# A change to the state-only turns of an RWKV-7 layer kernel: masked products, inverse additions, transposes and state products in another order

### Which function is being tuned?

```python
def step(s, inp):
    r_t, w_t, k_t, v_t, kk_t, a_t = inp
    sa = jnp.einsum('bhvk,bhk->bhv', s, -kk_t)
    s = (s * w_t[:, :, None, :]
         + sa[..., None] * (kk_t * a_t)[:, :, None, :]
         + v_t[..., None] * k_t[:, :, None, :])
    return s, jnp.einsum('bhvk,bhk->bhv', s, r_t)
```

### Which lines change?

In the state-only turns `be` is made right after the normalised keys, straight from ScalarE's tanh (`(tanh + 1) * kn`, then times -0.5 and the decay), so that ScalarE's halving copy of `ic` goes in all turns. Alpha is computed between the two steps of `be`. VectorE's three additions that finish the last turn's inverse (`tt`) come after these, at the start of the next turn, and in the order 2, 0, 1. TensorE runs the masked products of the first two pairs of heads first, the transposes of the values after them, and the transposes of `be` behind two of the three transposes of `tt16`. The copy of `u` from PSUM goes from ScalarE to VectorE. The state products move from between the transposes of `tt16` into level 0 of the inverse, and VectorE's state addition from level 0 to level 1. In the full turns the inverse additions stay at the end of the turn ahead, in the new order. The diff, without the lists of semaphores and the like copy of `ic` in phase A:

```diff
@@ -708,6 +706,7 @@
 
         levels = lambda n: range(6) if n == P else range(2)
         joins = lambda l: l == 5
+        INVERSE_ORDER = (2, 0, 1)
         correction = lambda g, n: bank(pC, g, n) if g < 2 else bank(pB, 1, n)
         NL = 6
         lix = lambda t, l, g: (t * NL + l) * 3 + g
@@ -957,13 +956,15 @@
                     act.activation(cut(ket[:, u], n), halves(key_bank(t), n), ACT.Copy).then_inc(S["kets"], 1)
                     if q >= 0 and full(t):
                         take(q, n2, 0, "x", "xs")
-                    act.wait_ge(S["bet"], done(t))
-                    act.activation(cut(bet[:, u], n), halves(pC, n), ACT.Copy).then_inc(S["bets"], 1)
-                    if q >= 0:
-                        take(q, n2, 1, "u", "us")
+                    if full(t):
+                        keep_rows(t, u, n)
+                        if q >= 0:
+                            take(q, n2, 1, "u", "us")
                     if outputs:
                         squares(q, n2)
                     for g in range(3):
+                        if g == 2 and not full(t):
+                            keep_rows(t, u, n)
                         act.wait_ge(S["t2"], done(3 * t + g))
                         act.activation(t16[0:n, 4 * g:4 * g + 4, 0:n], bank16(g, n), ACT.Copy).then_inc(S["t2s"], 1)
                     for l in levels(n):
@@ -993,6 +994,10 @@
                     finish(q, n2, pC)
                 act.drain().then_inc(turn["act"], 1)
 
+            def keep_rows(t, u, n):
+                act.wait_ge(S["bet"], done(t))
+                act.activation(cut(bet[:, u], n), halves(pC, n), ACT.Copy).then_inc(S["bets"], 1)
+
             def exponentials(t):
                 n, u = size(t), t % 2
                 wd = n + 1
@@ -1035,8 +1040,6 @@
                 for b in range(RB):
                     ins = act.activation(km[:, b, 0:n], ic[:, b, 0:n], ACT.Identity, scale=hka[:, b:b + 1], bias=cka[:, b:b + 1])
                 ins.then_inc(S["f"], 1)
-                act.wait_ge(S["f"], done(t))
-                act.activation(ic[:, :, 0:n], ic[:, :, 0:n], ACT.Copy, scale=0.5, bias=0.5).then_inc(S["ic"], 1)
                 exponentials(t)
 
             def take(q, n2, i, made, kept):
@@ -1080,16 +1083,19 @@
                     if full(t):
                         dve.wait_ge(S["tg"], done(fx(t)))
                         dve.tensor_scalar(sg[:, u, 0:n], sg[:, u, 0:n], 0.5, 0.5, ALU.mult, ALU.add).then_inc(S["sgm"], 1)
+                    dve.wait_ge(S["kn"], done(t))
+                    dve.wait_ge(S["tha"], done(t))
+                    dve.scalar_tensor_tensor(be[:, :, 0:n], ic[:, :, 0:n], 1.0, kn[:, :, 0:n], ALU.add, ALU.mult).then_inc(S["bt"], 1)
                     dve.wait_ge(S["ep"], done(t))
+                    dve.tensor_tensor(tok(ar[:, u, :, 0], n), tok(kn, n), seg(ep[:, u], n, 0), ALU.mult).then_inc(S["al"], 1)
+                    dve.wait_ge(S["bt"], done(t))
+                    dve.wait_ge(S["em"], done(t))
+                    dve.scalar_tensor_tensor(tok(be, n), tok(be, n), -0.5, seg(em[:, u], n, 1), ALU.mult, ALU.mult).then_inc(S["be"], 1)
                     if full(t):
                         dve.tensor_tensor(tok(ar[:, u, :, 1], n), tok(fm[:, 0:RB], n), seg(ep[:, u], n, 1), ALU.mult).then_inc(S["re"], 1)
-                    dve.wait_ge(S["kn"], done(t))
-                    dve.wait_ge(S["ic"], done(t))
-                    dve.scalar_tensor_tensor(be[:, :, 0:n], ic[:, :, 0:n], -1.0, kn[:, :, 0:n], ALU.mult, ALU.mult).then_inc(S["bt"], 1)
-                    dve.wait_ge(S["bt"], done(t))
-                    dve.wait_ge(S["em"], done(t))
-                    dve.tensor_tensor(tok(be, n), tok(be, n), seg(em[:, u], n, 1), ALU.mult).then_inc(S["be"], 1)
-                    dve.tensor_tensor(tok(ar[:, u, :, 0], n), tok(kn, n), seg(ep[:, u], n, 0), ALU.mult).then_inc(S["al"], 1)
+                    elif two:
+                        for g in INVERSE_ORDER:
+                            inverse(q, g, n2)
                 if t == 0:
                     dve.wait_ge(S["m3z"], done(0))
                 if t == 1:
@@ -1128,6 +1134,9 @@
                     norm_var(q, n2)
                 if outputs and n:
                     take_state(q, u2, n2)
+                if n and two and not full(t):
+                    dve.wait_ge(S["u"], done(q))
+                    dve.tensor_copy(xu[0:n2, 1].rearrange("p (b c d) -> p c b d", c=2, d=HD), of_heads(pD, n2)).then_inc(S["us"], 1)
                 if n:
                     if full(t):
                         dve.wait_ge(S["bonus"], done(fx(t)))
@@ -1147,7 +1156,7 @@
                             dve.wait_ge(S["tpt"], done(lix(t, l, g)))
                             src, dst = transposed(t, l, g, n)
                             dve.tensor_copy(dst, src).then_inc(S["ttd"], 1)
-                        if l == 0 and two and not outputs:
+                        if l == (0 if full(t) else 1) and two and not outputs:
                             take_state(q, u2, n2)
                         if outputs:
                             meanwhile(q, n2, l, n)
@@ -1165,12 +1174,11 @@
                         if g == 0 and t < NT and not early(t):
                             head(t + 1)
                             inverse_norms(t + 1)
-                    for g in range(3):
-                        hs = slice(4 * g, 4 * g + 4)
-                        if g == 0 and t < NT:
-                            unit_keys(t + 1)
-                        dve.wait_ge(S["nt"], done(3 * t + g))
-                        dve.tensor_tensor(tt[0:n, u, hs, 0:n], tt16[0:n, hs, 0:n], correction(g, n), ALU.add).then_inc(S["ttf"], 1)
+                    if t < NT:
+                        unit_keys(t + 1)
+                    if full(t + 1):
+                        for g in INVERSE_ORDER:
+                            inverse(t, g, n)
                 else:
                     dve.wait_ge(S["rs"], done(fx(q)))
                     dve.wait_ge(S["ow"], done(0))
@@ -1182,6 +1190,12 @@
                     take_state(q, u2, n2)
                     finish(q, n2, pC)
                 dve.drain().then_inc(turn["dve"], 1)
+
+            def inverse(t, g, n):
+
+                hs = slice(4 * g, 4 * g + 4)
+                dve.wait_ge(S["nt"], done(3 * t + g))
+                dve.tensor_tensor(tt[0:n, t % 2, hs, 0:n], tt16[0:n, hs, 0:n], correction(g, n), ALU.add).then_inc(S["ttf"], 1)
 
             def head(t):
                 n = size(t)
@@ -1299,33 +1313,23 @@
                     pe.wait_ge(S["kn"], done(t))
                     from_state(pD, u2, 0, n2)
                     inner(u2, range(0, 6) if full(t) else range(H), n2)
-                if n:
-                    pe.wait_ge(S["ttf"], done(3 * t - 1))
-                    pe.wait_ge(f_in, landed(t))
-                    turn6(lambda b: blk(pC, b, P, P, n), lambda b: fm[:, 2 * RB + b, 0:n], n, "vt", True)
-                if n:
+                if n and full(t):
+                    values(t, n)
                     pe.wait_ge(S["rr"], done(3 * t - 1))
                     pe.wait_ge(S["ke"], done(t))
-                    if full(t):
-                        turn6(lambda b: blk(pB, b, P, P, n), lambda b: ke[:, b, 0:n], n, "ket", True)
-                if two and n and full(t):
-                    inner(u2, range(6, H), n2)
-                if n:
+                    turn6(lambda b: blk(pB, b, P, P, n), lambda b: ke[:, b, 0:n], n, "ket", True)
+                    if two:
+                        inner(u2, range(6, H), n2)
                     pe.wait_ge(S["be"], done(t))
-                    if full(t):
-                        pe.wait_ge(S["vts"], done(t))
-                        turn6(lambda b: blk(pC, b, P, P, n), lambda b: be[:, b, 0:n], n, "bet", True)
+                    pe.wait_ge(S["vts"], done(t))
+                    turn6(lambda b: blk(pC, b, P, P, n), lambda b: be[:, b, 0:n], n, "bet", True)
                     pe.wait_ge(S["al"], done(t))
                     pe.wait_ge(S["em"], done(t))
-                    if full(t):
-                        pe.wait_ge(S["re"], done(fx(t)))
-                    for h0 in range(0, steps(t), 2):
-                        if h0 == 2 and full(t):
+                    pe.wait_ge(S["re"], done(fx(t)))
+                    for h0 in range(0, H, 2):
+                        if h0 == 2:
                             pe.wait_ge(S["kets"], done(t))
-                        if h0 == 4 and not full(t):
-                            pe.wait_ge(S["vts"], done(t))
-                            turn6(lambda b: blk(pC, b, P, P, n), lambda b: ke[:, b, 0:n], n, "ket", True)
-                        if two and h0 == 2 and full(t):
+                        if two and h0 == 2:
                             solve(q, u2, n2)
                         if outputs and h0 in (4, 6):
                             pe.wait_ge(S["bets"], done(t))
@@ -1339,30 +1343,24 @@
```

(82 more changed lines are left out.)

### What does the profiler show before the change?

One profiled execution on the slowest core, in us unless ns is written; L12 is line 12 of the kernel. 1 busy time (PEld: TensorE's weight loads), 2 busy tenths in 40 slices (PEclk: granted clock), 3 DMA queues, 4 the chain that ended last, 5 costly groups with the idle time before them and its releaser, 6 DMA issues. The chain is left out here.

```text
span 1542.6 us, 34025 instructions; the slowest of 8 cores (1527.4 to 1542.6 us)
## 1 busy us (share of the span) xinstructions
PE 1336.7 (87%) x14149; PEld 1213.4 (79%) x14149; DVE 999.8 (65%) x1987; ACT 670.7 (43%) x1268; POOL 408.2 (26%) x315
## 2 busy tenths in 40 slices
PE   6899999999968888888888888888887779899996
PEld 5889999999857767767767676776666659799996
DVE  4566455689147778777777777777766337677742
ACT  4201110133236656655666556566425215454531
POOL 1100000067312343433233434333343420200001
PEclk9999999999979999999999999999987759899998
DMA  5512321247320000000000000010000047265640
GB/s 166 167 61 98 112 69 52 75 128 199 99 84 13 12 24 24 24 24 24 24 9 17 24 24 24 24 36 18 23 8 1 8 133 233 83 207 181 210 167 29
DMA packets 81447, 113.33 MB, mean 73 GB/s; under 512 B 13520, under 2 KB 64976, under 8 KB 81296
## 3 DMA queue, kind: packets, MB, share of 16 engines
q1 hardware_dynamic: 81296, 111.16, 23.5%
HBM read 92.53 MB, written 18.61 MB: 72 GB/s over the span
## 5 line engine op out<-in xcount | busy, mean ns | idle before, releaser
L1145 DVE TENSOR_TENSOR b_x<-b_pB,f_space 128x512 f16<-128x512 f32 (+1 forms) x246 | 157.6, 672 | 60.8 <-PE b_pB L1507 60.2
L63 PE MATMUL a_pp<-a_xh,a_wh 128*128 128x280 f32 (+1 forms) x512 | 163.0, 318 | 5.9 <-DVE a_raw L457 4.3
L64 PE MATMUL a_pp<-a_xl,a_wh 128*128 128x280 f32 (+1 forms) x512 | 161.2, 315 | 0.0
L65 PE MATMUL a_pp<-a_xh,a_wl 128*128 128x280 f32 (+1 forms) x512 | 161.1, 315 | 0.0
L1767 DVE TENSOR_TENSOR c_wl<-k_masked,c_wh 128x1024 fp32r<-128x1024 f32 (+1 forms) x76 | 99.3, 1308 | 41.3 <-ACT c_wh L1724 39.3
L1507 PE MATMUL b_pB<-b_t,b_ph 128*128 128x128 f16 (+1 forms) x984 | 95.1, 220 | 35.5 <-DVE b_x L1145 11.1
L1724 ACT ACTIVATE c_wh<-k_masked 128x1024 fp32r<-128x1024 f32 (+1 forms) x76 | 85.6, 1128 | 80.9 <-PE c_pb L65 33.0
L63 PE MATMUL a_pp<-f_xh,a_wh 128*128 128x384 f32 (+1 forms) x312 | 102.8, 330 | 20.1 <-DVE a_wl L228 19.8
L1507 PEld LDWEIGHTS b_pB<-b_t,b_ph 128*128 128x128 f16 (+1 forms) x984 | 59.6, 97 | 66.3 <-ACT b_t L973 28.0
L973 ACT ACTIVATE b_t<-b_pA 128x512 f16<-128x512 f32 (+1 forms) x147 | 80.8, 549 | 60.7 <-PE b_pA L1519 57.3
L63 PEld LDWEIGHTS a_pp<-a_xh,a_wh 128*128 128x128 f32 x512 | 99.0, 193 | 7.4 <-POOL a_wl L228 4.8
(11 more groups left out here) (326 smaller groups left out, 3940.0 us busy)
## 6 DMA issues: line engine op xcount, KB each, us to landing
k_masked<-in_w_ffn_in SPq DMA_DIRECT2D x44, 512.0 KB, 3.4
a_wraw<-in_w_in SPq DMA_DIRECT2D x38, 512.0 KB, 4.8
f_space<-s_fm SPq DMA_DIRECT2D x14, 832.0 KB, 5.1
k_masked<-in_w_ffn_out SPq DMA_DIRECT2D x16, 704.0 KB, 4.4
s_fm<-a_out SPq DMA_DIRECT2D x52, 192.0 KB, 1.9
f_space<-in_xT SPq DMA_DIRECT2D x16, 384.0 KB, 6.9
s_fm<-a_out SPq DMA_DIRECT2D x33, 128.0 KB, 1.8
k_masked<-in_w_branch SPq DMA_DIRECT2D x8, 512.0 KB, 5.5
```

The source lines that it names most:

```text
L63: pe.matmul(out, lhs[0], rhs[0], start=first, stop=False)
L64: pe.matmul(out, lhs[0], rhs[1], start=False, stop=False)
L65: return pe.matmul(out, lhs[1], rhs[0], start=False, stop=last)
L1145: dve.tensor_tensor(x16[0:n, hs, 0:n], bank(pB, g % 2, n), lb, ALU.mult).then_inc(S["xm"], 1)
```

### What were the times without the change?

| | before |
|---|---|
| time, median of 3 runs | 1549.37 us (1548.68 to 1566.56) |
| span of the profiled execution, slowest core | 1542.6 us |
| spans of the 8 cores | 1527.4 to 1542.6 us |
| TensorE busy | 1336.7 us (87%) |
| VectorE busy | 999.8 us (65%) |
| ScalarE busy | 670.7 us (43%) |
| GpSimd busy | 408.2 us (26%) |
| granted TensorE clock, mean of the slowest core | 0.940 |
| from one state-only turn's decay products (line 1469) to the next turn's, 700.41 to 745.42 us | 45.0 us |

### Faster or slower?

New time over old: 1.008, so slower.

The changed kernel takes 1561.71 us (median of 4 runs) against 1549.11 us for the kernel before beside it: 12.6 us slower, a ratio of 1.008 with a 95% interval of 1.0063 to 1.0097. In some runs the cores of one die have a lower granted clock and the time is longer (1586.35 us in one run of the changed kernel); the medians are over all runs, the ratios and the profiles leave such runs out, so a ratio need not be the quotient of two medians.

What follows compares the result with a forecast made beforehand. A state-only turn was taken as bound by a chain between engines, mostly VectorE ahead of the levels. 2.1 + 0.2 - 1.1 = 1.2 us a turn over thirteen turns, about 16 us, gave 1533 us, range 1521 to 1551.

Steps and rivals of the forecast that it cites:

- The start of the turn: State-only turn, be and alpha ahead of the additions, ic copy gone: first masked product about 2.1 us sooner.
- The additions: VectorE's inverse additions (2.0 us) fall while TensorE makes the first two heads' products, and cost nothing.
- way to a slower end: State block and u copy delay levels (1.5 + 1.0 us), start wins only 1.5: turns 1.0 us longer, 1562 us.
- The gain passes the masked chain whole: VectorE is busy without a break from the first masked product to 731.68, so the start's gain arrives there whole.
- The wait ahead of level 0 less the copy of u: VectorE's 1.17 us wait for TensorE goes, its copy of u (about 1.0 us) replaces it: 0.2 us gained.
- The state products in level 0: 1.5 us of TensorE now stand in level 0, among short gaps; an estimated 1.1 us of them is lost.

Runs made afterwards that it cites:

- the half of the change that holds this move made alone: Kernel before plus late beta transposes, VectorE's copy of u, state products in level 0 and state addition in level 1: 1577.34 us, ratio 1.0172.
- the new start of the turn alone: Kernel before plus be, alpha and masked products ahead of the inverse additions and the ic copy gone: 1547.77 us, ratio 0.9992.

### Why was the prediction wrong?

The prediction was 1533 us, faster by 16 us; the kernel takes 1561.7 us, slower by 12.6 us. The main cause of the loss is the move of the state products into the levels of the inverse. It lengthened the stretch from the first level to the next decay products from 12.57 to 13.94 us at full clock, and, by making the state addition late for GpSimd, cost another 6.7 us once, in turns 2 and 3. With the half of the change that holds this move made alone the kernel took 1577.3 us (ratio 1.0172); with the other half alone 1547.8 us (0.9992); with five sixths of the state products left out of the changed kernel 1546.8 us.

The forecast is missed by more than that loss. A state-only turn was to be 1.2 us shorter and is 0.8 us longer on average. Of the 2.0 us between, 1.25 us are missing at the start of the turn, 0.2 us are the additions, and 0.5 us are the levels with the wait ahead of them; the few long turns come on top.

- **The start of the turn, forecast 2.1 us sooner: 0.85 us.** This is the step that failed most. The masked products on TensorE wait for be and alpha, three steps of VectorE. The forecast of the gain had no term for what GpSimd does at the new place of be and alpha (only its way to a slower end named it), although in the kernel before the one step that began while GpSimd's product ran took 2.27 us and the others 0.96 and 0.95 us. Ahead of the additions two steps run into GpSimd's two products and take 2.14 and 2.39 us. With GpSimd's products cut to 8 columns they took 0.96 and 0.95 us, the first masked product came 2.44 us sooner, and the kernel took 1533.3 us. That this is the forecast time is chance: the kernel so cut still has the longer levels and the long turn 2. The Trainium skill, "SBUF — State Buffer", section "Who interferes with whom", says that a VectorE instruction with two SBUF inputs contends with a GpSimd instruction that reads SBUF. This trace agrees for the tensor_tensor of alpha, 2.39 us beside GpSimd and 0.95 us alone.
- **The additions, forecast to cost nothing: 0.5 us at full clock.** The first masked copy follows the first masked product by 1.67 us instead of 1.17 us, because it waits for the last addition. Where TensorE was at its lower clock before (2.09 us) nothing is lost, so the mean is 0.2 us.
- **The gain passes the masked chain whole: right.** From the first masked copy to the end of tt16 it is 8.50 us before and 8.49 us after.
- **The wait ahead of level 0 less the copy of u, forecast 0.2 us: about right.** VectorE starts level 0 0.79 us behind tt16, before 0.72 us in some turns and 1.17 us in others. So the gain is 0.16 us on average, and nothing in the turns with 0.72 us: the 1.17 us that the forecast read was not the wait of every turn.
- **The state products in level 0, forecast 1.1 us lost: 1.4 us at full clock** (12.57 to 13.94 us), nearly the whole block of 1.5 us. The third product of level 1 stands behind it, and VectorE idles 1.19 us there. The lower clock, now in nearly each turn, adds up to 1.0 us in the turns where it falls into the levels (14.94 us); with these the mean is 14.16 us. With products of zeros in TensorE's 2.0 us gap ahead of the last transposes of tt16 the mean turn fell by 0.3 us, from 45.15 to 44.81 us.
- **Not foreseen: GpSimd's order.** The later state addition holds up GpSimd, whose memsets (5.25 us) in turn 2 then reach the next keys. With the memsets behind the keys the kernel took 1554.9 us, 6.8 us less. Turn 14, the first full one, is 1.6 us longer too, 55.51 for 53.95 us. It took 55.83 us with the new start of the turn alone and 53.95 us with the other half alone, so it comes with the new start; the cause stays open.
- **The way to a slower end, given as 1562 us by 1.0 us a turn, had part of the mechanism, and its time by luck:** alpha and be are stretched by GpSimd and nearly the whole state block is lost. But the start wins 0.85 us and not 1.5, the copy of u did not delay the levels, a steady turn is 0.8 us longer and not 1.0, and over half of what the turns lose (10.5 of 18.2 us) comes from turns 1, 2, 3 and 14.

The new start of the turn alone brought nothing although its masked products came 0.86 us sooner: TensorE's order behind them (copy of bet, state products, second transposes) was as in the kernel before, and VectorE's idle time ahead of level 0 grew to 1.37 us and more. The other half, with the late transposes of be and the moved state products, takes that wait away and pays more for it in the levels.

### What carries over to other kernels?

A block of products that is moved off one wait must be put where TensorE idles by as much; in a loop that passes work among three engines 1.5 us of TensorE cost nearly 1.5 us. When VectorE's work is reordered, price each step by what GpSimd does at its new place, above all by whether GpSimd's product starts first, and not by its duration at the old one. And follow a delayed result to the engines off the path: one that works in program order can carry the delay into the one turn in which it has other work.

### What did the runs show of the hardware?

VectorE's 768-element fp32 instructions with two SBUF inputs were stretched by GpSimd's tensor_tensor of the same width when GpSimd's had started first. In the traces of the kernel before and the changed one, over all eight cores, 352 of them began while such a product of GpSimd was under way: each ended 0.81 to 0.82 us after that product, and so took 2.12 to 2.57 us. Another 152 began first and overlapped it: they took 0.94 to 0.96 us. A scalar_tensor_tensor was stretched as the tensor_tensor was.

The granted clock fell from 2.4 to 1.2 GHz for short stretches: it averaged 0.97 from 656 to 1009 us of the changed kernel, where TensorE was busy 292.86 of 353 us. In one turn, after a 1.99 us gap of TensorE ahead of the last transposes, its next products ran at full clock (four products in 0.39 us at 735.03) and the ones behind them slower (0.63 us at 735.55 and 736.83), so the lower clock came behind the gap and met the levels:

```profile
733.40 0.39 PE L1391 MATMUL b_pC<-b_ident,b_tt 128*128 128x128 f16 x4 [1.99 <-DVE b_tt L1130]
735.03 0.39 PE L1555 MATMUL b_pC<-b_x,b_tt 128*128 128x128 f16 x4
735.55 0.63 PE L1555 MATMUL b_pA<-b_x,b_tt 128*128 128x128 f16 x4
736.83 0.63 PE L1555 MATMUL b_pC<-b_x,b_tt 128*128 128x128 f16 x4
740.27 0.39 PE L1555 MATMUL b_pA<-b_x,b_tt 128*128 128x128 f16 x4
```
